# Sampled-position convolution sums of two channel blocks: a tree of additions on GpSimd in place of one VectorE reduction

### What does this kernel compute?

```python
CONV_K = 31
def causal_dwconv(h, buf, w, b):
    k = w.shape[0]
    full = jnp.concatenate([buf.astype(h.dtype), h], axis=1)
    out = lax.conv_general_dilated(
        full, w.astype(h.dtype)[:, None, :], window_strides=(1,), padding="VALID",
        dimension_numbers=("NWC", "WIO", "NWC"), feature_group_count=h.shape[-1])
    return out + b.astype(h.dtype), full[:, full.shape[1] - (k - 1):]
...
        if layer % 2 == 0:
            i = layer // 2
            proj = h @ p["w_in_ab"][i]
            xa = proj[..., :D_A]
            a = proj[..., D_A:D_A + D_B]
            gt = proj[..., D_A + D_B:]
            ya, pb = multi_scale_pool(xa, pool_bufs[i], start_pos, p["pool_w"][i], p["pool_scale"][i])
            glu = a * jax.nn.sigmoid(gt)
            c, cb = causal_dwconv(glu, conv_bufs[i], p["conv_w"][i], p["conv_b"][i])
            yb = jax.nn.silu(layernorm(c, p["conv_norm_g"][i], p["conv_norm_b"][i]))
            x = x + jnp.concatenate([ya, yb], axis=-1) @ p["w_out_ab"][i]
...
```

### What does the change do?

For channel blocks 2 and 3, VectorE's reduction `sum_samples` of the 31 products of each of the 64 sampled positions is left out. GpSimd sums them instead in `fold_samples`: seven additions, of which the first six halve the products in place (columns 0 to 14 take in 15 to 29, then 0 to 6 take in 7 to 13, 0 to 2 take in 3 to 5, columns 2 and 14 take in 6 and 30, 0 takes in 1, 0 takes in 2) and the seventh writes the sum to the output of the convolution. Each waits for the one before by the new semaphore `fold_step`. Block 2 is folded after `make_glu(3)`, block 3 after `windows(3)`. Blocks 0 and 1 keep VectorE's reduction.

```diff
@@ -57,6 +57,7 @@
     POOL_TAPS = (0, 1)
+    POOL_FOLDS = (2, 3)
     FB = ffn_state.shape[3] // NS
@@ -412,7 +413,7 @@
-        conv_summed = sem("conv_summed")
+        conv_summed, fold_step = sem("conv_summed"), sem("fold_step")
@@ -1699,6 +1700,21 @@
+            def fold_samples(c):
+
+                pool.wait_ge(tap_products_ready, c + 1)
+                part = lambda first, step, n: bass.AP(tap_products.tensor, tap_products.offset + first,
+                                                      [tap_products.ap[0], [DS * TAPS, NS], [TAPS, DS], [step, n]])
+                column = lambda k: tap_products[:, :, :, k]
+                sums = [(part(0, 1, 15), part(15, 1, 15)), (part(0, 1, 7), part(7, 1, 7)), (part(0, 1, 3), part(3, 1, 3)),
+                        (part(2, 12, 2), part(6, 24, 2)), (column(0), column(1)), (column(0), column(2))]
+                for n, (into, other) in enumerate(sums):
+                    if n or c > POOL_FOLDS[0]:
+                        pool.wait_ge(fold_step, POOL_FOLDS.index(c) * len(sums) + n)
+                    nc.gpsimd.tensor_tensor(into, into, other, ALU.add).then_inc(fold_step, 1)
+                pool.wait_ge(fold_step, (POOL_FOLDS.index(c) + 1) * len(sums))
+                nc.gpsimd.tensor_tensor(smp(conv_o[:, c, PR:T]), column(0), column(14), ALU.add).then_inc(taps_summed, 1)
+
             split_n(4)
             sample_products(0)
             split_n(5)
@@ -1723,12 +1739,14 @@
             split_n(12)
             split_n(13)
             make_glu(3)
+            fold_samples(2)
             add_conv(2)
             split_n(14)
             windows(2)
             pool_lo(1)
             split_n(15)
             windows(3)
+            fold_samples(3)
             pool_lo(2)
             pool_lo(3)
             for m in range(1, 2 * KD - 1):
@@ -2116,9 +2134,7 @@
             conv(2, 0, 9)
             evacuate(8)
-            conv(2, 9, 13)
-            sum_samples(2)
-            conv(2, 13, 15)
+            conv(2, 9, 15)
             evacuate(9)
             conv(2, 15, V_TAPS[2])
             merge(2)
@@ -2126,9 +2142,7 @@
             conv(3, 3, 16)
             evacuate(11)
-            conv(3, 16, 21)
-            sum_samples(3)
-            conv(3, 21, V_TAPS[3])
+            conv(3, 16, V_TAPS[3])
             merge(3)
```

### What does the profiler show before the change?

The page is one execution under the profiler, slowest core; times in us unless marked ns, Lnnn a source line. Parts: engine busy times, 40 slices in busy tenths (PEclk is TensorE's granted clock), DMA queues, the critical chain, the costliest instruction groups (busy, mean ns, idle before and its releaser), DMA issues. The chain is left out here.

```text
span 1159.0 us, 21575 instructions
## 1 busy us (share of the span) xinstructions
PE 1145.0 (99%) x8350; PEld 1118.6 (97%) x8350; DVE 808.3 (70%) x1476; ACT 575.5 (50%) x1110; POOL 713.2 (62%) x687
## 2 busy tenths in 40 slices
PE   9999999999999999999999999999999999999998
PEld 8887999999999999999999999999999999999996
DVE  5999767878667877775623744388686778677743
ACT  7466555544554465453612533355445545554443
POOL 3995344459867985882564223333698679858730
PEclk9999999999999999999999999999999999999999
DMA  6311242302421423131432222322033214231422
GB/s 233 117 55 37 68 146 73 101 28 92 131 79 29 164 73 92 56 128 59 143 92 74 85 70 73 105 82 79 28 112 127 64 55 137 74 92 55 137 79 81
DMA packets 35909, 104.50 MB, mean 90 GB/s; under 512 B 5136, under 2 KB 7184, under 8 KB 35792
## 3 DMA queue, kind: packets, MB, share of 16 engines
q1 hardware_dynamic: 31792, 99.84, 27.3%
q10 hardware_dynamic: 4016, 3.30, 1.0%
HBM read 98.81 MB, written 4.79 MB: 89 GB/s over the span
## 5 line engine op out<-in xcount | busy, mean ns | idle before, releaser
L594 PE MATMUL psum<-x_hi,w_hi 128*128 128x320 f32 (+2 forms) x1564 | 337.7, 297 | 1.3 <-POOL w_lo L1612 1.3
L594 PE MATMUL psum<-x_lo,w_hi 128*128 128x320 f32 (+2 forms) x1564 | 334.6, 296 | 0.0
L594 PE MATMUL psum<-x_hi,w_lo 128*128 128x320 f32 (+2 forms) x1564 | 334.6, 296 | 0.0
L1612 POOL TENSOR_TENSOR w_lo<-w_raw,w_hi 128x1024 fp32r<-128x1024 f32 (+1 forms) x86 | 184.3, 2148 | 192.7 <-ACT w_hi L1026 192.7
L594 PEld LDWEIGHTS psum<-x_hi,w_hi 128*128 128x128 f32 x1564 | 258.5, 188 | 3.6 <-POOL w_lo L1612 1.6
L594 PEld LDWEIGHTS psum<-x_hi,w_lo 128*128 128x128 f32 x1564 | 258.5, 188 | 0.0
L594 PEld LDWEIGHTS psum<-x_lo,w_hi 128*128 128x128 f32 x1564 | 258.5, 188 | 0.0
L2344 DVE SCALAR_TENSOR_TENSOR psum<-arena,params,psum 128x608 f32<-128x608 f32 x176 | 150.2, 853 | 58.9 <-ACT psum L1406 55.8
L1754 POOL TENSOR_TENSOR w_lo<-arena,w_hi 128x384 fp32r<-128x384 f32 x120 | 131.3, 1115 | 49.5 <-ACT w_hi L1317 49.5
L830 PE MATMUL psum<-block_hi,w_hi 128*128 128x288 f32 x504 | 148.9, 296 | 0.0
L830 PE MATMUL psum<-block_lo,w_hi 128*128 128x288 f32 x504 | 148.6, 295 | 0.0
(11 more groups left out here) (248 smaller groups left out, 2142.6 us busy)
## 6 DMA issues: line engine op xcount, KB each, us to landing
w_raw<-in_w_up SPq DMA_DIRECT2D x44, 512.0 KB, 3.6
arena<-in_w_up SPq DMA_DIRECT2D x44, 512.0 KB, 4.3
arena<-in_w_down SPq DMA_DIRECT2D x24, 384.0 KB, 3.5
w_raw<-in_w_down SPq DMA_DIRECT2D x24, 384.0 KB, 3.2
w_raw<-in_w_in_c SPq DMA_DIRECT2D x16, 512.0 KB, 3.6
w_raw<-in_w_in_ab SPq DMA_DIRECT2D x11, 512.0 KB, 3.6
w_raw<-in_w_out_ab SPq DMA_DIRECT2D x16, 256.0 KB, 2.7
w_raw<-in_w_out_c SPq DMA_DIRECT2D x8, 512.0 KB, 3.5
```

The source lines that it names most:

```text
L594: last = nc.tensor.matmul(PS[:, 2 * (q % 2 if slot is None else slot) + half, 0:b - a], w[q][:, k * P:(k + 1) * P], r[:, r_at, a:b], start ...
L1612: nc.gpsimd.tensor_tensor(w_lo[slot][:, at:at + nk * P], raws[RAW_SLOT[RAW[u]]][:, 0:nk * P], w_hi[slot][:, at:at + nk * P].bitcast(F32), ...
```

### How fast was the old version?

| | before |
|---|---|
| median of three runs | 1160.79 us |
| the profiled execution's own time | 1160.76 us |
| span of the trace | 1159.0 us |
| TensorE (PE) busy | 1145.0 us, 99% |
| VectorE (DVE) busy | 808.3 us, 70% |
| ScalarE (ACT) busy | 575.5 us, 50% |
| GpSimd (POOL) busy | 713.2 us, 62% |

### What happened to the run time?

New time over old: 1.0072, so slower.

| | before | after |
|---|---|---|
| median | 1161.15 us (1160.4 to 1162.16, 4 runs) | 1169.43 us (1168.76 to 1169.73, 4 runs) |
| ratio to before, 95% interval | | 1.0072 (1.006 to 1.0084) |
| span of the trace | 1159.0 us | 1167.3 us |
| GpSimd busy | 713.2 us | 724.5 us |
| VectorE busy | 808.3 us | 805.2 us |

A forecast was written before the change was run, and what follows sets the result against it. TensorE, busy for 99% of the span, was taken to bound the kernel. 1160.8 us plus 6.5 us for the mean's later start gave 1167.3 us; 0.2 us for the clock made 1167.5 us, range 1164.5 to 1171.0.

The forecast's parts named there:

- the term of the clock: TensorE ahead of the mean: 0.2 us added for the chance that its granted clock drops in some 5 us of idleness.
- The hand-over from the convolution to the mean sets the end, and a delay there is paid in full: Mean's matmuls start at 114.83 us after 1.20 us of idleness; no later TensorE idle time takes up a delay.
- Relieving VectorE buys little: Two VectorE sums of 2.21 us removed; little gained, since GpSimd and TensorE end the stage as late as VectorE.
- A tree costs about 6.5 us: Each GpSimd tree: seven dependent steps of about 2.8, 1.3, 0.7, 0.5 and three times 0.32 us, plus gaps.
- The queues pass on only a part of the first tree: Idleness and pauses absorb part: GpSimd's last window ends at 114.7 instead of 110.6 us, the mean starts 6.5 us later.
- The wait for the one product buffer: ScalarE's block 3 products need the buffer the first tree frees, beginning at 100.1 instead of 93.56 us.
- The strongest way in which the kernel would hardly be slower: Small additions cost half, tree fits GpSimd's pauses, mean starts by 116.5 us: 1162.5 us; chance of within 0.2%: 0.05.

### Why was the prediction right in direction and range, and wrong in the term of the clock?

The change cost 8.3 us (1161.15 to 1169.43 us); 1167.5 us was predicted, with a range of 1164.5 to 1171.0 us. The main cause is that GpSimd, whose work TensorE's mean over the channels needs, was given two trees of 6.49 and 6.25 us ahead of that mean and became the last to finish. TensorE therefore started the mean at 120.73 instead of 114.83 us. The second cause is that TensorE's granted clock fell to 0.50 in the 5.15 us for which it had to wait, which cost another 2.6 us.

- **The hand-over from the convolution to the mean sets the end, and a delay there is paid in full.** Right. With both trees and seven additional matmuls in TensorE's idle time, so that the clock stayed up, the mean started 5.7 us later than before and the kernel was 5.8 us slower. Before, TensorE had waited only 1.20 us ahead of the mean. After, the wait is 5.15 us and the last addition of the second tree ends it, as TensorE's list of waits shows:

```profile
PE psum L753 <- POOL arena L1716: 5.2, 1, 5.2
PE psum L746 <- POOL squares L1662: 1.5, 1, 1.5
PE psum L595 <- DVE last_group_lo L2237: 1.5, 1, 1.5
...
PE psum L916 <- ACT arena L1541: 1.2, 1, 1.2
...
PE psum L990 <- POOL w_lo L1613: 0.8, 1, 0.8
```

  The last three lie later in the kernel. They were 1.5, 1.2 and 0.8 us before as well: no later wait took the delay up.
- **Relieving VectorE buys little.** Right. Two reductions of 2.2 us went, but VectorE then stood idle before its last addition for TensorE's share of the convolution, and for the mean behind that:

```profile
114.31 0.69 DVE L2149 TENSOR_TENSOR arena<-psum,arena 128x512 f32<-128x512 f32 x1 [3.31 <-PE psum L731]
124.95 2.75 DVE L2152 SCALAR_TENSOR_TENSOR arena<-psum,arena 128x576 f32<-128x576 f32 x4 [9.95 <-PE psum L753]
```

- **A tree costs about 6.5 us.** Right in the total, 6.49 and 6.25 us from start to start, and in part by luck. The steps were priced at about 6.3 us and the gaps between them at some 0.2 us. The steps of the first tree took 5.88 us: 2.29 (960 elements, priced at 2.8), 1.24 (448), 0.60 (192), 0.64 (128), 0.33, 0.37 and 0.41 us (64 each). The gaps took 0.6 us. The reduction on VectorE that a tree replaces had taken 2.21 us.
- **The queues pass on only a part of the first tree.** Right in kind. It delayed GpSimd by 3.6 us, mainly because GpSimd's pauses in this stretch shrank from 1.46 + 0.71 + 2.02 us to 1.52 us, that is by 2.7 us. With the first tree alone the kernel was 1.7 us slower, with the second alone 4.1 us, of which 2.2 us were the later start of the mean. The two delays of the start do not add up, 1.5 + 2.2 being less than 5.9 us: the slack ahead of the mean can be used once. The 6.5 us predicted for the start of the mean were 5.9 us, because the second tree began 0.5 us earlier than reckoned and was 0.25 us shorter. ScalarE's products for the last channel block, which were to end at 112.0 us, had ended at 110.96 us.
- **The wait for the one product buffer**, in which ScalarE stands idle until the first tree is done, was foreseen as a part of the way and not as the main cost. Right. With a second buffer for the last block and both trees kept, the kernel was still 6.8 us slower; so the buffer is worth 1.4 to 1.9 us.
- **The clock was the term that failed.** The prediction gave 0.2 us to the chance that the granted clock drops in the idleness. It dropped to 0.50 in both profiled kernels with 5.15 us of it (the change as it is, and that with a second product buffer). With the change as it is, the slow stretch cost 2.6 us: the mean took 4.18 instead of 2.18 us, and the first pair of matmuls behind it 1.09 instead of 0.64 us. With seven additional matmuls in the idle time, whose results the mean overwrote, the clock stayed at 1.00 and the kernel was 5.8 instead of 8.3 us slower. The Trainium skill (TensorE: Matmul & The Clock Gate, What's actually happening) names two levels, a lower one behind an idle stretch and the full one after sustained work. The trace agrees: 0.50 from 120 to 126 us, 0.99 in the 4 us behind.

The sum came out at 6.7 us instead of 8.3 us because the delay of the mean was reckoned 0.6 us too large and the clock 2.4 us too small; together that makes 8.5 us, of which the span shows 8.3 us. That the two errors have opposite signs is luck: the forecast came 0.6 us closer by it. The strongest way in which the kernel would hardly be slower, a tree at half the price that fits into GpSimd's pauses, did not come about: the steps of a tree took 5.88 us, and the pauses could take up 2.7 us of the 12.7 us of both trees.

### What carries over to other kernels?

These runs suggest comparing when each engine finishes at the next hand-over, and not their busy shares over the span, before work is moved: GpSimd was busy for 62% of the span and VectorE for 70%, and yet the move made GpSimd the last to finish. No run here shows a placement at which the move pays. Slack ahead of a hand-over absorbs work once, so two small moves can cost more together than the sum of each (8.3 against 1.7 and 4.1 us here). When TensorE is the bottleneck and a change makes it wait for several microseconds, price the wait twice, for the idle time and for the slow work behind it.

### What did the runs show of the hardware that was not expected?

- After 5.15 us of idleness TensorE's clock was 0.50 in the two kernels profiled with such a wait, and the loss on top of the wait was 2.5 to 2.6 us. After waits of 0.98 to 1.56 us it stayed at 1.00 in this stretch. In the kernel with the second tree alone, whose profiled execution waited 3.52 us, the mean clock differed between executions (0.996 to 0.999), and their spans lay between 1160.8 and 1164.5 us; a median hides such a spread.
- The clock could fall behind the idleness: in the kernel with 3.52 us of it, it read 1.00 from 116 to 117 us, 0.79 in the next microsecond, in which TensorE resumed (117.05 us), and 0.50 in the one after. With both trees it had fallen before TensorE resumed at 120.73 us.
- GpSimd's addition of 128 elements in columns 12 and 24 apart (0.64 us) took as long as that of 192 elements in adjacent columns (0.60 us). The Trainium skill (GPSIMD Engine Reference, Performance pitfalls for Q7 kernels) tells of a slower read at wide steps in programs for GpSimd's own cores. Whether this is the same was not tried; the additions of 64 elements, 31 apart, took 0.33 to 0.41 us, against 0.32 us for a multiplication of 64 elements that lie together in rows of eight.
